# VectorE's order in the HGRN block: a job's mask and first eight states ahead of the next job's cumulative sum

**Trace summary.** One profiled execution on the slowest core, in us unless ns is written; L12 is line 12 of the kernel. 1 busy time (PEld: TensorE's weight loads), 2 busy tenths in 40 slices (PEclk: granted clock), 3 DMA queues, 4 the chain that ended last, 5 costly groups with the idle time before them and its releaser, 6 DMA issues. The chain is left out here.

```text
span 3153.6 us, 38382 instructions
## 1 busy us (share of the span) xinstructions
PE 2899.1 (92%) x15496; PEld 2345.0 (74%) x15496; DVE 1298.7 (41%) x1946; ACT 996.9 (32%) x1488; POOL 994.3 (32%) x478
## 2 busy tenths in 40 slices
PE   6889886789999998899998989999899999999998
PEld 3767775668888887879545768888677877886686
DVE  7856555551182134530234236411354454203523
ACT  3245543233211212412114323222333333325432
POOL 1221221112232222654002424444243444342342
PEclk9989897789999999999998999999999999999999
DMA  6400100311152123432431225332211011121121
GB/s 238 144 27 14 47 28 1 133 68 54 68 184 76 54 94 112 147 109 91 137 97 67 83 111 193 134 107 86 89 54 41 29 39 41 54 100 46 55 87 67
DMA packets 48531, 268.60 MB, mean 85 GB/s; under 512 B 5633, under 2 KB 6913, under 8 KB 27649
## 3 DMA queue, kind: packets, MB, share of 16 engines
q1 hardware_dynamic: 48384, 266.55, 24.3%
HBM read 264.43 MB, written 2.10 MB: 85 GB/s over the span
## 5 line engine op out<-in xcount | busy, mean ns | idle before, releaser
L420 POOL TENSOR_TENSOR shared_w_lo<-stage,shared_w_hi 128x2048 fp32r<-128x2048 f32 (+1 forms) x127 | 555.9, 4378 | 1246.9 <-ACT shared_w_hi L391 1246.9
L582 POOL TENSOR_TENSOR shared_w_lo<-stage,shared_w_hi 128x512 fp32r<-128x512 f32 (+2 forms) x233 | 297.2, 1305 | 612.5 <-ACT shared_w_hi L574 612.5
L391 ACT CAST shared_w_hi<-stage 128x2048 fp32r<-128x2048 f32 (+1 forms) x127 | 224.3, 1767 | 282.1 <-PE f_acc L484 183.2
L906 DVE TENSOR_TENSOR ffn_hidden<-f_acc,ffn_gate 128x512 f32<-128x512 f32 x66 | 37.7, 599 | 397.2 <-PE f_acc L484 389.1
L484 PE MATMUL f_acc<-norm_b_hi,shared_w_hi 128*128 128x512 f32 (+1 forms) x672 | 174.0, 340 | 0.0
L484 PE MATMUL f_acc<-norm_b_lo,shared_w_hi 128*128 128x512 f32 (+1 forms) x672 | 173.5, 339 | 0.0
L484 PE MATMUL f_acc<-ffn_hi,shared_w_hi 128*128 128x512 f32 (+1 forms) x528 | 159.7, 356 | 1.0 <-DVE ffn_lo L910 1.0
L484 PE MATMUL f_acc<-ffn_lo,shared_w_hi 128*128 128x512 f32 (+1 forms) x528 | 159.4, 356 | 0.0
L649 PE MATMUL two_acc<-norm_f_hi,shared_w_hi 128*128 128x512 f32 (+1 forms) x312 | 129.5, 415 | 9.0 <-DVE norm_f_lo L778 9.0
L896 ACT CAST ffn_hi<-ffn_hidden 128x768 f32 (+3 forms) x44 | 32.0, 728 | 332.9 <-DVE ffn_hidden L906 332.9
L574 ACT CAST shared_w_hi<-stage 128x1024 fp32r<-128x1024 f32 (+2 forms) x117 | 114.7, 1023 | 53.0 <-PE last_acc L649 42.9
(11 more groups left out here) (594 smaller groups left out, 6692.1 us busy)
## 6 DMA issues: line engine op xcount, KB each, us to landing
stage<-in_w_f0i SPq DMA_DIRECT2D x22, 1024.0 KB, 4.9
stage<-in_w_f1i SPq DMA_DIRECT2D x22, 1024.0 KB, 4.9
stage<-in_w_rv SPq DMA_DIRECT2D x16, 1024.0 KB, 4.9
mod_slots_a<-in_w_mod SPq DMA_DIRECT2D x24, 512.0 KB, 6.3
stage<-in_w_rqk SPq DMA_DIRECT2D x12, 1024.0 KB, 5.0
mod_slots_f<-in_w_mod SPq DMA_DIRECT2D x24, 512.0 KB, 3.6
mod_slots_e<-in_w_mod SPq DMA_DIRECT2D x24, 512.0 KB, 5.5
stage<-in_w_dqkv SPq DMA_DIRECT2D x12, 1024.0 KB, 4.9
```

What stands on the lines that cost most here:

```text
L391: nc.scalar.copy(w_hi[:, slot, 0:size], stage[:, slot, 0:size]).then_inc(hi_ready, 1)
L420: nc.gpsimd.tensor_tensor(w_lo[:, slot, 0:size], stage[:, slot, 0:size], w_hi[:, slot, 0:size].bitcast(F32), ALU.subtract)\
L582: last = nc.gpsimd.tensor_tensor(w_lo[:, index % 2, part], stage[:, index % 2, part], w_hi[:, index % 2, part].bitcast(F32), ALU.subtract)
L906: last = nc.vector.tensor_tensor(hidden[:, s:s + m], res[1][:, b, 0:m], gate[:, s:s + m], ALU.mult)
```

**Timings so far.**

| what | value |
|---|---|
| time, median of 3 runs | 3162.05 us (3155.21 to 3162.72) |
| span of the profiled execution | 3153.6 us |
| TensorE busy | 2899.1 us, 92% |
| VectorE busy | 1298.7 us, 41% |
| ScalarE busy | 996.9 us, 32% |
| GpSimd busy | 994.3 us, 32% |
| mean granted TensorE clock | 0.958 of full speed |
| TensorE busy in the 245 us from 340 to 585 us, where the HGRN block lies | 182.68 us |

**Task.**

```python
def gla_chunked(q, k, v, log_f, s0):
    ...
    cum = jnp.cumsum(lc, axis=3)
    ref = cum[:, :, :, CHUNK // 2:CHUNK // 2 + 1]
    scores = jnp.einsum('bhntd,bhnsd->bhnts', qc * jnp.exp(cum - ref), kc * jnp.exp(ref - cum))
    lower = jnp.tril(jnp.ones((CHUNK, CHUNK), dtype=bool))
    o_intra = jnp.einsum('bhnts,bhnse->bhnte', jnp.where(lower, scores, 0.0), vc)
    cum_last = cum[:, :, :, -1:]
    decay = jnp.moveaxis(jnp.exp(cum_last[:, :, :, 0]), 2, 0)[..., None]
    o_inter, s = chunk_scan(qc * jnp.exp(cum), kc * jnp.exp(cum_last - cum), vc, decay, s0)
    return (o_intra + o_inter).reshape(b, h, l, dv), s

def gates(f_raw):
    f = lb + (1.0 - lb) * jax.nn.sigmoid(to_heads(f_raw, HGRN_HEADS).astype(F32))
    return 1.0 - f, jnp.log(f)
```

**Modification.** In the loop over the jobs, VectorE's `exponents(n + 1)` (forget gates, cumulative sum and distances of the next job) is issued behind `mask_scores(n)` and `chain_states(n, 0, 8)` and no longer ahead of them. The other engines' programs stay as they are.

```diff
                     for n in range(JOBS):
                         more.upto(begin_of[n])
-                        if n + 1 < JOBS:
-                            exponents(n + 1)
                         mask_scores(n)
                         more.upto(step_place(n, "states"))
                         chain_states(n, 0, 8)
+                        if n + 1 < JOBS:
+                            exponents(n + 1)
                         more.upto(step_place(n, "states_2"))
                         chain_states(n, 8, LINKS)
```

**Effect.** Change in run time: +0.73%.

The changed kernel takes 3185.22 us (median of 4 runs, 3180.91 to 3189.35), beside 3158.63 us for the kernel before on the same chip (4 runs): a ratio of 1.0073, with a 95% interval of 1.005 to 1.0095. The change makes the kernel slower: by 23 us as the ratio has it, by 26.6 us between the two medians.

What follows compares the result with a forecast made beforehand. TensorE was taken to bound the kernel, in the HGRN block too. Losses of 2.2 + 2.1 + 3.5 + 3.5 + 1.6 + 2.1 + 3.0 = 18 us, taken as 16, gave 3178 us, range 3163 to 3190.

Steps and rivals of the forecast that it cites:

- Job 6 without filler: Block's tail, no projection matmuls between pieces: 7.9 us state wait goes, next job's transposes start later; about +3 us.
- Jobs with filler: Jobs where projection matmuls fill TensorE between pieces; in job 1 the accumulator-freeing copy starts 2.1 us later, TensorE pays.
- Job 5: HGRN block: said to look the same as job 1, a loss of 2.1 us.
- job 4: HGRN block: gains in the scan's wait and loses 1.6 us.
- Job 0: HGRN block: said to look the same as job 1, a loss of 2.2 us.
- Jobs 2 and 3: HGRN block: said to lose like job 6, where a longer wait replaces the state wait; estimated 3.5 us each.
- The rival of the forecast: GpSimd's products have slack, copies don't hold TensorE: 14.1 us of waits go, 3148 us; faster by over 0.3%: 0.10.
- the end of the sum: Total over the jobs: 18 us, taken as 16 since one job's lateness may cover the next's.

**Why the prediction was right, and where its sum fell short.**

The forecast was 3178 us, 16 us over the 3162 known then, with a range of 3163 to 3190. The changed kernel takes 3185.22 us, 0.73% slower (0.5 to 0.95%) than the kernel before, whose median in the same comparison was 3158.63 us.

**The main cause.** VectorE's sums for the next job (forget gates, scan, distances) start behind the mask and the first eight states, and TensorE needs what hangs on those sums sooner than it needs the states. In the HGRN block, from the first score product of job 0 to the first product of the output projection, TensorE stands 76.6 us and stood 57.4 before, 19.3 more; that is most of the 27.4 us by which the block grew. With nothing but the forget gates put back ahead of the mask, so that the logarithm is taken meanwhile, it stands 66.3 us: 1.6 us less lateness (0.68 us for the gates and 0.91 for the logarithm's way) in each of seven jobs took off 10.3 us, by 1.0 to 1.9 us in each of the seven. With the mask alone ahead of the sums, and the states behind them, it stands 63.4 us.

**The gain is real, and smaller than the new waits.** The prediction said that the waits for the states would go and a longer wait come in their place. Waits for states fell from 14.1 to 6.6 us; waits at the transposes of the next job's keys rose from 1.6 to 21.9 us, and those for the copies that free TensorE's accumulators from 6.2 to 14.1. Of the 14.1 us for states, 3.2 lie in job 7, which has no next job, and 3.4 stayed in job 6 for the mask and the chain themselves, so 7.5 us was all that the change gave back.

**Job 6 without filler: about +3 us forecast, 3.9 measured.** The forecast put the end of the distances some 4.6 us later and the transposes behind the exponentials and GpSimd's product, 2.6 us later. Counted from the job's first score product, the distances end 4.1 us later in the trace, and the transposes start 2.4 us later. The wait of 7.9 us for states did not go whole, as forecast, but became 3.4 for states, 7.6 for the first transposes and 1.6 for the second (0.7 before).

**Jobs with filler: about 2.1 us each forecast.** VectorE was said to run without a hole before, and to wait for scores and state products after, so that the copy that frees an accumulator comes 2.1 us later. In job 1 the copy came 2.0 us later and TensorE stood 2.0 us longer. Job 5 lost 2.0 (2.1 forecast) and job 4 1.3 (1.6). Job 0 lost 3.7 (2.2): 2.3 for its copy, as forecast, and 1.4 for VectorE's two products of the queries, which took 1.33 and 2.03 us beside a GpSimd instruction and not 0.96 and 0.95.

**Jobs 2 and 3: 3.5 us each forecast, as an estimate, 2.6 and 3.8 measured.** With the changed order in jobs 2, 4 and 6 alone, these three stand 8.8 us longer and the others 0.2. The rival of the forecast, that the key products had slack and 14.1 us would simply go, fails here: VectorE idled up to 11.5 us ahead of the scan in these jobs, and the order still lost.

**The step that fell short** is the end of the sum. The jobs added up to 18 us, and the forecast took 16 "since a lateness in one job may cover that of the next". The sum of the waits shows no such cover: it came to 19.3 us. And the sum had no term for VectorE's own instructions getting longer, 1.4 us in job 0, and none for TensorE's clock. The same 1306 matmuls of the block took 172.0 us at a mean granted clock of 0.77, and 163.9 us at 0.82 before: 8.1 us more. Together this is 27.4 us in the block of the profiled execution; over all runs the change costs 23 us, with a margin of about 7, by the ratio, and 26.6 us between the medians. The waits were forecast by their mechanism; that the time also lies inside the range owes something to luck, since the range had room for a clock's part that the forecast did not know of, and its 3162 us to start from was 3.4 us over the later median.

**What stays open** is how much of the 8.1 us belongs to the change. With the new order in jobs 2, 4 and 6 alone TensorE stood 9.0 us longer and its matmuls took 2.3 us less than before; with the mask alone ahead it stood 6.0 us longer and they took 6.1 us more. These are single profiles, and the clock's part does not follow the waits in them: job 0 in the order of before, with the same 3.07 us of standing, had matmuls of 16.9 us in one profile and 14.4 in another. The medians do not follow the waits either: with the gates put back the kernel took 3164.84 us, 20 less than with the full change, of which the waits explain 10.3.

**What to carry to other kernels.**

Where one engine serves two chains in program order, sort its instructions by when the waiting engine needs the end of each chain, and follow both to that end. Here the states are one step from TensorE, and the forget gates are several (logarithm, scan, distances, exponentials, key product); the copies that free TensorE's accumulators stood behind the same sums. Delaying the sums cost 20.3 us at the transposes and 7.9 at the copies, and the earlier states gave 7.5. An engine's idle time ahead of an instruction is no free room if what it idles for arrives together with what is moved in.

**What the runs showed of the hardware.**

VectorE's product of the queries with the exponentials, 128 x 768 elements with both inputs in SBUF, takes 0.95 us by itself. There are two in each job, and the second took 2.02 to 2.55 us when a GpSimd instruction ran beside it. Before this happened once in the eight jobs, after four times, so that VectorE's query products of the eight jobs grew from 16.8 to 21.4 us in sum. TensorE paid for it where it needed the product at once: at the end of job 0 it stood 1.40 us for one of 2.03 us. Job 7's in the kernel after, from the timeline of all engines:

```profile
557.24 1.01 DVE L1962 TENSOR_TENSOR hgrn_q_ref<-hgrn_q_ref,hgrn_q 128x768 f32<-128x768 f32 x1 [2.33 <-ACT hgrn_q_cum L2062]
557.39 2.51 POOL L2118 TENSOR_TENSOR hgrn_k_ref<-hgrn_k_ref,hgrn_forget 128x768 f32<-128x768 f32 x1
...
558.17 2.55 DVE L1963 TENSOR_TENSOR hgrn_q_cum<-hgrn_q_cum,hgrn_q 128x768 f32<-128x768 f32 x1
```

Both engines pay: the key product beside it took 2.51 us, and 1.81 alone. With the key products cut to 8 of 768 columns, job 7's second query product took 0.95 us. The Trainium skill, page "SBUF — State Buffer", section "SBUF: two separate sides", says that a VectorE instruction with two SBUF inputs and a GpSimd instruction that reads SBUF take one shared port pair in turn, each for a whole instruction. The rows agree with it: the key product, started during the first query product, ends at 559.90, 1.65 us behind that product's end (1.81 us alone), and the second query product ends 0.82 us behind the key product.

TensorE's clock was lower behind one of the new waits. In job 2 three transposes took 0.49 us before, at a granted clock of 1.00 (from 422.18 to 424.00 us), the upper of its two levels (2.4 GHz). After, they took 0.90 us right behind a wait of 5.34 us, at a granted clock of 0.50 (from 430.02 to 434.20 us), the lower level (1.2 GHz). The mean granted clock of that job fell from 1.00 to 0.87 of full speed.
